# Mask products in four of TensorE's waits of a two-layer diffusion step

### What is the reference?

```python
def layer_norm(x, g, b):
    xc = x - x.mean(-1, keepdims=True)
    var = (xc * xc).mean(-1, keepdims=True)
    return xc * lax.rsqrt(var + EPS) * g + b

# every layer, twice: mixer, then experts
x = layer_norm(ALPHA * x + gate * sublayer(x * (1 + scale) + shift), g, b)

def moe_ffn(h, router_w, router_b, wg, wu, wd):
    x = h.reshape(b * length, d)
    scores = jax.nn.sigmoid((x @ router_w).astype(F32))
    biased = scores + router_b
    # best group by its two best experts, then top 2 inside it
    ...
    for e in range(N_EXPERTS):
        he = jax.nn.silu(x @ wg[e]) * (x @ wu[e])
        y = y + gates[:, e:e + 1] * (he @ wd[e])
```

### What does the change do?

A new helper, `keep_busy`, multiplies the identity by 512 columns of a constant mask, `level`, into a PSUM bank whose content is not needed any more. Five such products stand in site 1 behind the variance, three in site 2 behind the wait for the variance's reader, four ahead of the rank product of each layer, behind a wait for the token copies that stood behind the rank product before, and one between the rank product and the first dispatch.

```diff
+        def keep_busy(pe, bk, n):
+
+            for _ in range(n):
+                pe.matmul(bk[:, :], ident, c_("level")[:, 0:512], start=True, stop=True)
+
         def ln_pe(pe, site):
...
+            if site == 1:
+                keep_busy(pe, bank[LN_BANKS[site][0]], 5)
+            if site == 2:
+                pe.wait_ge(S("ln_eps"), site + 1)
+                keep_busy(pe, bank[LN_BANKS[site][1]], 3)
             if site < 3:
                 pe.wait_ge(S("ln_h"), 2 * site + 2)
...
                 ada_columns(pe, LN_JOBS[2 * L][k], bank[LN_JOB_BANKS[k]])
+            pe.wait_ge(S("htok_copied"), 4 * (L + 1))
+            keep_busy(pe, bank[5], 4)
             pe.wait_ge(S("chosen_ready"), L + 1)
             pe.matmul(bank[1][:, 0:32], c_("lt"), chosen, start=True, stop=True)
             pe.matmul(bank[1][:, 32:64], c_("mean"), chosen, start=True, stop=True).then_inc(S("rank_done"), 1)
-
-            pe.wait_ge(S("htok_copied"), 4 * (L + 1))
+            keep_busy(pe, bank[5], 1)
             pe.wait_ge(S("sel_ready"), 4 * L + 2)
```

### What did one profiled run look like?

The page is one execution under the profiler, slowest core; times in us unless marked ns, Lnnn a source line. Parts: engine busy times, 40 slices in busy tenths (PEclk is TensorE's granted clock), DMA queues, the critical chain, the costliest instruction groups (busy, mean ns, idle before and its releaser), DMA issues. The chain is left out here.

```text
span 1110.8 us, 13877 instructions
## 1 busy us (share of the span) xinstructions
PE 983.9 (89%) x5502; PEld 569.6 (51%) x5502; DVE 349.3 (31%) x820; ACT 217.0 (20%) x513; POOL 134.4 (12%) x149
## 2 busy tenths in 40 slices
PE   7899998897989898977999998899696989898986
PEld 3344466764323333336788677578585323333334
DVE  1101125248101010123333677668427400101004
ACT  2110045031200010013333421213102200000003
POOL 1000000000000000001000266575001000000000
PEclk9899999896989999998999899999896999999998
DMA  9995772162999999995655400222234699999981
GB/s 379 401 408 219 315 307 76 38 245 107 401 431 427 427 428 427 427 428 228 244 211 207 173 1 1 76 76 77 76 130 173 254 414 427 428 427 426 429 377 39
DMA packets 22444, 299.50 MB, mean 270 GB/s; under 512 B 2592, under 2 KB 2720, under 8 KB 4320
## 3 DMA queue, kind: packets, MB, share of 16 engines
q1 hardware_dynamic: 20880, 292.45, 64.3%
q0 software_dynamic: 1488, 6.03, 1.4%
HBM read 295.32 MB, written 3.15 MB: 269 GB/s over the span
## 5 line engine op out<-in xcount | busy, mean ns | idle before, releaser
L547 PE MATMUL bank<-ring,arena 128*32 128x512 f32 (+1 forms) x1216 | 203.0, 607 | 7.1 <-DMA ring<-slots 7.1
L565 PE MATMUL bank<-ring,arena 128*32 128x512 f32 (+1 forms) x608 | 112.4, 671 | 32.3 <-DMA ring<-slots 27.2
L547 PEld LDWEIGHTS bank<-ring,arena 128*32 128x32 f32 (+1 forms) x1216 | 61.2, 125 | 144.1 <-issue 133.6
L821 DVE TENSOR_TENSOR arena<-arena,bank 128x256 f32<-128x256 f32 x28 | 11.8, 421 | 302.1 <-ACT arena L650 302.1
L975 PE MATMUL bank<-act_t,ring 128*128 128x256 f32 x384 | 89.4, 387 | 6.3 <-DVE act_t L432 6.3
L1529 PE MATMUL bank<-ring,act_t 128*128 128x512 f32 x192 | 87.4, 608 | 3.2 <-DVE act_t L1794 2.5
L975 PEld LDWEIGHTS bank<-act_t,ring 128*128 128x128 f32 x384 | 72.4, 194 | 20.0 <-DVE act_t L432 6.7
L565 PEld LDWEIGHTS bank<-ring,arena 128*32 128x32 f32 (+1 forms) x608 | 32.1, 134 | 94.3 <-issue 84.5
L888 POOL COPY arena<-arena 128x512 f32 (+1 forms) x34 | 17.5, 515 | 391.8 <-PE bank L547 306.5
L1529 PEld LDWEIGHTS bank<-ring,act_t 128*128 128x128 f32 x192 | 36.3, 195 | 51.2 <-issue 46.4
L905 PE MATMUL bank<-act_t,ring 128*128 128x256 f32 x256 | 59.9, 396 | 1.6 <-ACT act_t L1267 0.9
(11 more groups left out here) (323 smaller groups left out, 1284.5 us busy)
## 6 DMA issues: line engine op xcount, KB each, us to landing
ring<-slots SPq DMA_DIRECT2D x138, 2048.0 KB, 12.7
cst<-consts SPq DMA_DIRECT2D x1, 1260.5 KB, 36.8
act_t<-x_t POOLq DMA_DIRECT2D x1, 1024.0 KB, 12.7
ring<-state POOLq DMA_DIRECT2D x1, 1024.0 KB, 5.2
out_st<-arena POOLq DMA_DIRECT2D x4, 256.0 KB, 2.8
out_y<-arena SPq DMA_DIRECT2D x4, 256.0 KB, 2.1
par<-params SPq DMA_DIRECT2D x1, 613.0 KB, 3.9
arena<-nat_bias POOLq DMA_DIRECT2D x1, 512.0 KB, 22.1
```

The source lines that it names most:

```text
L547: last = pe.matmul(bk[to:to + wide, :], x[:, 4 * m + c, wide * e:wide * e + wide], w[:, c, 512 * t:512 * t + 512], start=(m == 0 and c == ...
L565: last = pe.matmul(bank[3][to:to + wide, :], ht[:, col + wide * e:col + wide * e + wide], w[:, f, 512 * t:512 * t + 512], start=(f == 0), ...
```

### What were the times without the change?

| what | value |
|---|---|
| time, median of 3 runs | 1114.04 us (1110.41 to 1114.46) |
| the profiled execution: its own time, its span | 1112.55 us, 1110.8 us |
| TensorE matmul busy, weight load busy | 983.9 us (89%), 569.6 us |
| VectorE, ScalarE, GpSimd busy | 349.3, 217.0, 134.4 us |
| mean granted clock of TensorE | 0.948 |
| HBM over the span | 269 GB/s; 427 to 428 GB/s through most of both mixtures of experts |
| TensorE waiting on ring loads, L565 and L547 | 27.2 and 7.1 us |
| L526, 16 products of 128 x 512 (32 records) at 277.27 us, clock 2.4 GHz | 14.00 us |
| L975, 32 records at 518.35 us, clock 2.4 GHz | 7.15 us |
| L486 of the first router at 246.99 us, clock 2.4 GHz | 1.07 us |
| TensorE done ahead of the first rank product (L322), last token copy of ScalarE (L633) | 252.22, 251.37 us |

### Did it help?

Change in run time: -0.71%.

The change makes the kernel faster by 0.7%: 1106.92 us, median of 11 runs (1099.52 to 1113.06), against 1114.46 us for the kernel before (11 runs, 1109.32 to 1121.59); ratio 0.9929, 95% interval 0.9905 to 0.9953.

A forecast was written before the change was run, and what follows sets the result against it. TensorE's waits for short VectorE chains lower its clock, and the full ring holds the weight stream behind. Counting 5 us for both dispatches and 2.7 for delta stage and router gives 7.7 us: 1106.3 us, range 1100.5 to 1111.5.

The forecast's parts named there:

- What bounds the place: First mixture: TensorE's wait of 4.73 us drops the clock; the full ring, freed after gate and up, holds the weight stream.
- VectorE's cap: First mixture, second part of the dispatch: VectorE's selection, ready at 272.41 against a start at 277.27, caps the gain at 4.8 us.
- A bit over half of both dispatches, 5 us: Both mixtures' rank, dispatch and gate products: 5 us counted, from at most 4.8 in the first and about 4 in the second.
- Most of the delta stage's 1.8 us and the router's 1.4: Delta stage entry and second router: mask products shorten the waits to 1.9 and 0.9 us; 2.7 us counted for both.
- The rival: Clock still falls before both dispatches, mask products delay them half a microsecond, other gains lost in DMA waits: 1115; no separate chance.
- the case that all is held: Both mixtures, delta stage and second router: every forecast gain comes in full, 12 us, giving 1102 us; not expected.

### Why was the prediction right in its sum and wrong in its parts?

The main cause of the gain is the first mixture of experts, where TensorE entered the first dispatch at 2.4 instead of 1.2 GHz. Its dispatch fell from 7.06 to 3.76 us, its gate and up products from 9.23 to 7.07, and the second part of the dispatch began 5.1 us earlier, counted from the router. From the router's first product to that second part, all four kernels traced with these products show 25.2 us, all four without them or with 32-column ones 29.8 to 30.9. The medians differ by 7.5 us. That the cause is the filled wait, and not the moved wait or the order, is shown by the same products 32 columns wide: ratio 1.0016 (0.9989 to 1.0042), with dispatches of 7.06 us in both layers.

- **What bounds the place.** The forecast was that the clock lost in the wait is paid in the dispatch, and that the ring stands still until the gate and up products end, so the weight stream starts earlier by what they gain. This held: the first ring wait of the expert blocks ended 63.5 us behind the router before and 58.6 after, 4.9 us earlier. The Trainium skill, "TensorE: Matmul & The Clock Gate", section "What's actually happening", calls the clock's ratio binary, half or full; the trace agrees, as the dispatch stretches read 0.50 or 1.00 and 0.63 is an average over both.
- **VectorE's cap.** The forecast was that the selection would end the next wait and cap the gain at 4.8 us. The wait ahead of the second part is now put down to that selection, 2.43 us long; the gain was 5.1 us, since the rank product came out sooner and moved the selection with it, whose end lies 25.1 us behind the router in place of 25.4.
- **"A bit over half of both dispatches, 5 us".** The sum came close, the split did not: the first layer's came whole, in every trace, and the second layer's hardly at all in the change's own (0.3 us from the rank product to the dispatch's second part, 19.26 to 18.94). There 1.80 us stayed open, the clock fell between the rank product and the dispatch, at about 850.8 us, and the dispatch took 7.06 us. With six products in place of four ahead of that rank product (and the delta stage's products taken out) it took 3.76 us, and the stretch from the router to the second part 25.1 us instead of 28.9. So the 64-column dispatch can hold the clock in that layer too. That the 1.80 us left open lost it is not shown: in the kernel with the dispatch's products alone 1.21 us stayed open there, as in the first layer, and the clock still fell, within the dispatch (6.49 us).
- **"Most of the delta stage's 1.8 us and the router's 1.4".** The router, forecast at 1.4 us, gave 0.9 in its own products (1.94 to 1.07 us) and 1.1 up to the rank product (11.07 to 9.94 us). The delta stage gave nothing, and this step failed. I took a wait of 1.9 us as short enough for the clock; 2.04 us were left, the clock fell about 0.7 us behind the wait's end, and the first products still took 5.41 us. More filling did not pay either in the one trace that has it: with seven products they took 3.72 us, but the clock fell within the 32-column products after them, and the whole entry took 17.4 us instead of 15.7. With no product there at all it took 15.4 to 16.1 us in the traces. By these rows the parts come to about 6.5 us (5.1, 0.3, 1.1 and nothing) where 7.7 were forecast and the medians differ by 7.5, so the number came closer than its parts.
- **The rival.** This was that the clock falls anyway and the mask products then delay the dispatch, 1115 us. The first half came in the second layer, where the dispatch ran at the low clock; the delay did not. The idling ahead of the rank product was still 1.2 and 1.8 us, and the second layer's dispatch began 2.0 us behind the start of the rank product, 2.3 in the kernel before.
- **The lead on its way to the end.** The lead reaches the end of the first mixture: its last wait for a ring load ends 236.3 to 236.5 us behind the router in the four traces with the 512-column products at the dispatch, and 240.0 to 242.5 in the four others. Yet the traces of the two kernels differ by 3.6 us in span, half of what the medians say. Behind that wait the kernel before held the clock (3.64 us of products) and the changed one did not (6.47 us), 2.8 us; the kernel with 32-column products, which has no lead, lost it there too (5.94 us), and the kernel before is the only one of eight that held it. The Trainium skill, "TensorE: Matmul & The Clock Gate", section "HAM oscillation — how this bites in real kernels", describes tiles that start at the low clock because of a wait for DMA; this row agrees, 4.43 us of wait and products that take 6.47 us instead of 3.64.

With every wait filled nearly to its end the kernel took 1102.56 us, ratio 0.9898 (0.9870 to 0.9927): the 1102 us of the case that all is held, though at the delta stage that kernel held only the first products and then lost more than it had won. The agreement with the number is therefore partly chance.

What stays open: the parts do not add up by their times. The dispatch's products alone gave a ratio of 0.9973 (0.9945 to 1.0001), those of the delta stage and the second router without them 1.0031 (1.0005 to 1.0057) and those of the second router alone 1.0011 (0.9976 to 1.0047); together they leave the whole, 0.9929, better than their sum. The trace of the kernel with 1.0031 has a stall of 5.5 us in the second layer that no profile row explains and that did not appear with the router's products alone; the traced execution is the slowest of that kernel's twelve. Runs of one kernel spread by 10 us and more, and the time goes with the mean granted clock (of 29 runs of the kernel before, 1124.49 us at 0.936 and 1109.71 us at 0.948); even ahead of the first place that changes, the first router's first product came between 243.2 and 253.7 us in the eight traces. So what each place is worth is read here from stretches of the traces, and the total from the times.

### What carries over to other kernels?

Where TensorE waits for a short chain of other engines and then has work on the critical path, products without a use can hold its clock. How much of the wait may stay open is not settled here: behind 1.80 and 2.04 us left open the clock fell, but it also fell behind 1.21 us once, and it held over waits of 1.64 us (first router) and 2.43 us (second part of the dispatch) in the same trace. Look at what follows the wait first: the gain counts where a stream stands still until that work ends (the ring here), and in one trace it was undone within a run of narrow products right behind it. With a clock that falls at different places from trace to trace, compare stretches from a common starting point in several traces, with a control that does everything except fill the wait.

### What did the runs show of the hardware?

The clock fell in a stretch without a gap: with seven mask products at the delta stage it stood at 1.00 up to 510 us and at 0.50 from 510.5 us on, about 3 us into 32 records of 32-column products (4.22 us), and was still at 0.50 from 511 to 517 us, although TensorE was busy throughout. This is one trace; in the seven others the same 32 records ran at the high clock (3.65 to 3.66 us). In the other direction, 7.06 us of 64-column products at 0.50 did not raise it, neither before the change nor in the second layer after it; it rose only in the gate and up products with 512 columns behind them, about 4.4 us and 2.3 us after these began (windows view: 0.66 from 270 to 271 us before the change; 0.50 up to 861 us and 1.00 behind it after). Once the clock is up, the same 64-column dispatch ran at it to its end (3.76 us) in the first layer of all four kernels with mask products there, and in the second layer of the two with six of them; in the second layer with four and nothing ahead of the router it fell on the way (6.49 us, then 9.25 of gate and up).
